# Dense gates: interleaved banks copied out in runs of four, scalings moved to ScalarE and VectorE

**Profiler page.** How to read it: one execution, slowest core, us unless ns; L and a number is a source line. 1 busy time by engine, 2 the same in 40 slices (tenths; PEclk the granted TensorE clock), 3 DMA queues, 4 the chain that set the end, 5 groups by cost and what they waited for, 6 DMA issues and landing times. The chain is left out here.

```text
span 4291.9 us, 59614 instructions
## 1 busy us (share of the span) xinstructions
PE 3913.8 (91%) x19690; PEld 3318.8 (77%) x19690; DVE 2998.7 (70%) x5177; ACT 1507.8 (35%) x2282; POOL 1304.5 (30%) x938
## 2 busy tenths in 40 slices
PE   8957899998889999999989588989978999999998
PEld 6756787766678888888867577877666888888887
DVE  3379433398878888888833784324987888888887
ACT  2141322226933333333321523221277333333333
POOL 0044111143533333333200441120444333333332
PEclk9979999999999999999999799999999999999999
DMA  3200221234798888888732003222347988888886
GB/s 119 70 11 0 94 83 64 79 117 132 191 328 294 300 295 297 299 294 300 238 100 70 11 1 108 79 74 73 122 140 220 318 300 295 296 300 295 300 293 215
DMA packets 475863, 774.15 MB, mean 180 GB/s; under 512 B 243152, under 2 KB 296144, under 8 KB 475472
## 3 DMA queue, kind: packets, MB, share of 16 engines
q1 hardware_dynamic: 402000, 504.00, 36.0%
q0 software_dynamic: 73728, 268.47, 18.7%
HBM read 708.14 MB, written 64.23 MB: 180 GB/s over the span
## 5 line engine op out<-in xcount | busy, mean ns | idle before, releaser
L2392 POOL DMA_INDIRECT exp_u_gathered<-in_peer_u,row_experts x256 | 400.1, 1563 | 1143.1 <-DVE exp_row_a L2497 1052.7
L126 PE MATMUL banks<-exp_v_hi,exp_w_hi 128*128 128x512 f32 x1536 | 609.9, 397 | 43.0 <-DVE exp_w_lo L2531 43.0
L127 PE MATMUL banks<-exp_v_hi,exp_w_lo 128*128 128x512 f32 x1536 | 602.8, 392 | 0.0
L128 PE MATMUL banks<-exp_v_lo,exp_w_hi 128*128 128x512 f32 x1536 | 600.6, 391 | 0.0
L126 PE MATMUL banks<-act_hi,exp_uT_hi 128*128 128x384 f32 x1568 | 533.6, 340 | 12.5 <-DVE exp_uT_lo L2492 12.5
L128 PE MATMUL banks<-act_lo,exp_uT_hi 128*128 128x384 f32 x1568 | 532.8, 340 | 0.0
L127 PE MATMUL banks<-act_hi,exp_uT_lo 128*128 128x384 f32 x1568 | 532.7, 340 | 0.0
L2454 ACT CAST exp_v_hi<-v_raw 128x1024 fp32r<-128x1024 f32 x256 | 267.6, 1045 | 410.2 <-PE banks L128 395.2
L2492 DVE TENSOR_TENSOR exp_uT_lo<-uT_raw,exp_uT_hi 128x1024 fp32r<-128x1024 f32 x200 | 244.9, 1225 | 232.7 <-ACT exp_uT_hi L2447 232.7
L126 PEld LDWEIGHTS banks<-exp_v_hi,exp_w_hi 128*128 128x128 f32 x1536 | 290.1, 189 | 128.7 <-DVE exp_w_lo L2531 68.9
L2505 DVE SCALAR_TENSOR_TENSOR residual<-v_gathered,exp_row_w,residual 128x1024 f32<-128x1024 f32 x256 | 328.3, 1282 | 15.6
(11 more groups left out here) (370 smaller groups left out, 7775.1 us busy)
## 6 DMA issues: line engine op xcount, KB each, us to landing
v_raw<-in_peer_v SPq DMA_DIRECT2D x256, 512.0 KB, 5.4
uT_raw<-in_peer_uT SPq DMA_DIRECT2D x200, 512.0 KB, 5.0
exp_gates<-dense_gates SPq DMA_DIRECT2D x256, 192.0 KB, 5.0
win_project_raw<-in_w_in SPq DMA_DIRECT2D x32, 1024.0 KB, 5.4
sel_early_u<-in_peer_uT SPq DMA_DIRECT2D x48, 512.0 KB, 3.6
dense_gates<-gate_block SPq DMA_DIRECT2D x6, 4096.0 KB, 20.8
cross_raw<-in_w_xkv SPq DMA_DIRECT2D x16, 1024.0 KB, 5.0
wpq_project_raw<-in_peer_wq SPq DMA_DIRECT2D x16, 1024.0 KB, 5.1
```

The costliest lines, as they stand in the source:

```text
L126: pe.matmul(out, lhs[0], rhs[0], start=first, stop=False)
L127: pe.matmul(out, lhs[1], rhs[0], start=False, stop=False)
L128: return pe.matmul(out, lhs[0], rhs[1], start=False, stop=last)
L2392: pool.indirect_dma_start(out, None, table, bass.IndirectOffsetOnAxis(SL.row_idx[:, slot:slot + 1], 0)).then_inc(done, 16)
```

**Old kernel.**

| | us |
|---|---|
| median of three timed runs | 4307.56 (4304.26 to 4316.2) |
| the profiled execution's own time | 4293.74 |
| span of the profiled execution | 4291.9 |
| TensorE busy | 3913.8 (91%) |
| VectorE busy | 2998.7 (70%) |
| ScalarE busy | 1507.8 (35%) |
| GpSimd busy | 1304.5 (30%) |
| VectorE, one-hots of the gate stage, 192 instructions | 294.4 |

**Task.**

```python
def peer_ffn(h, peer_wq, peer_keys, peer_u, peer_v):
    ...
    top_s, top_pos = lax.top_k(cand_s, PEER_TOPK)
    eidx = jnp.take_along_axis(cand_i, top_pos, axis=-1)
    gate = jax.nn.softmax(top_s, axis=-1)
    ...
    def block(args):
        xb, eb, gb = args
        u = peer_u[eb]
        a = jax.nn.gelu(jnp.einsum('thkd,td->thk', u, xb).astype(jnp.float32))
        wgt = (a * gb).astype(xb.dtype)
        return jnp.einsum('thk,thkd->td', wgt, peer_v[eb])
```

**Modification.**

- The scaling of groups 0, 1 and 2 is done by ScalarE. In group 3 VectorE does it within the compare: one instruction for the first keys, then four (one per token) that compare the second key with the iota and multiply by the gate. GpSimd has no work left in the stage.
- TensorE writes the product of token k of a group to every fourth element of the bank, starting at k, so that the four tokens are interleaved. ScalarE's copy reads the bank in order and writes runs of four adjacent elements, where it wrote single elements 64 apart.
- ScalarE's order in a round is: scale 0, copy 2 of the round before, scale 1, copy 3, scale 2, copies 0 and 1.
- The loads of the first two early expert tiles are issued ahead of the four loads for the expert stage.

```diff
     with Stage(nc, "gate") as st:
         oh = st.sb("one_hots", [P, NR, 2, SUB, P])
-        gh = st.sb("gated_one_hots", [P, NR, SUB, P])
+        gh = st.sb("gated_one_hots", [P, LAST, SUB, P])
...
         @b.vector
         def _(dve):
+            shape = [P, 2, SUB, P]
             with dve.Fori(0, DTOK // BATCH) as it:
                 for q in range(NR):
                     dve.wait_ge(mm, it * NR + q + 1)
-                    shape = [P, 2, SUB, P]
-                    dve.tensor_tensor(oh[:, q], SL.idx[:, :, bass.ds(first(it, q), SUB)][:, :, :, None].broadcast_to(shape),
-                                      res.iota[:, None, None, :].broadcast_to(shape), ALU.is_equal).then_inc(ok, 1)
-
-        @b.gpsimd
-        def _(pool):
-
-            with pool.Fori(0, DTOK // BATCH) as it:
-                for q in range(0, NR, 2):
-                    g = SL.g[:, bass.ds(first(it, q), SUB)][:, :, None].broadcast_to([P, SUB, P])
-                    pool.wait_ge(ok, it * NR + q + 1)
-                    pool.tensor_tensor(gh[:, q], oh[:, q, 1], g, ALU.mult).then_inc(gp, 1)
+                    keys = SL.idx[:, :, bass.ds(first(it, q), SUB)]
+                    if q < LAST:
+                        dve.tensor_tensor(oh[:, q], keys[:, :, :, None].broadcast_to(shape),
+                                          res.iota[:, None, None, :].broadcast_to(shape), ALU.is_equal).then_inc(ok, 1)
+                        continue
+                    dve.tensor_tensor(oh[:, q, 0], keys[:, 0, :, None].broadcast_to(shape[:1] + shape[2:]),
+                                      res.iota[:, None, :].broadcast_to(shape[:1] + shape[2:]), ALU.is_equal)
+                    for k in range(SUB):
+                        i = dve.tensor_scalar(oh[:, q, 1, k, :], res.iota[:], SL.idx[:, 1, bass.ds(first(it, q) + k, 1)],
+                                              SL.g[:, bass.ds(first(it, q) + k, 1)], ALU.is_equal, ALU.mult)
+                    i.then_inc(gv, 1)
...
-                    if q % 2 == 0:
-                        pe.wait_ge(gp, it * (NR // 2) + q // 2 + 1)
+                    if q < LAST:
+                        pe.wait_ge(ga, it * LAST + q + 1)
                     else:
-                        pe.wait_ge(ga, it * (NR // 2) + q // 2 + 1)
+                        pe.wait_ge(gv, it + 1)
                     pe.wait_ge(cp, it * NR + q + 1)
+                    four = PS[:, q, :].rearrange("p (i t) -> p i t", t=SUB)
                     for k in range(SUB):
-                        i = pe.matmul(PS[:, q, k * P:(k + 1) * P], gh[:, q, k, :], oh[:, q, 0, k, :],
+                        i = pe.matmul(four[:, :, k], gh[:, q, k, :] if q < LAST else oh[:, q, 1, k, :], oh[:, q, 0, k, :],
                                       start=True, stop=True)
...
-                    act.copy(gb[half][:, :, bass.ds(r * BATCH + q * SUB, SUB)].rearrange("p i t -> p t i"),
-                             PS[:, q, :].rearrange("p (t i) -> p t i", t=SUB)).then_inc(cp, 1)
+                    act.copy(gb[half][:, :, bass.ds(r * BATCH + q * SUB, SUB)],
+                             PS[:, q, :].rearrange("p (i t) -> p i t", t=SUB)).then_inc(cp, 1)
...
+                    gate(first_it, 0)
                     gate(first_it, 1)
-                    gate(first_it, 3)
                     act.wait_ge(so[half], 16 * pair + 16)
+                    gate(first_it, 2)
                     take_out(half, first_it, 0, (0, 1))
                     with act.Fori(1, PER) as r:
                         it = first_it + r
+                        gate(it, 0)
+                        take_out(half, it - 1, r - 1, (2,))
                         gate(it, 1)
-                        take_out(half, it - 1, r - 1, (2, 3))
-                        gate(it, 3)
+                        take_out(half, it - 1, r - 1, (3,))
+                        gate(it, 2)
                         take_out(half, it, r, (0, 1))
...
         @b.sync
         def _(sp):
+            def load(i, half):
+                sp.dma_start(pu[:, half], U[bass.ds(i * GROUP + EARLY_SEL * GROUP + GROUP - 1, 1)]
+                             .rearrange("a p k e -> (a p) k e")).then_inc(pu_in[half], 16)
+
+            load(0, 0)
+            load(1, 1)
             for half in range(2):
                 sp.sem_inc(so[half], 16)
                 sp.dma_start(SL.ur[:, half], U[half]).then_inc(ahead, 16)
                 sp.dma_start(SL.vr[:, half], V[half * P:(half + 1) * P, :]).then_inc(ahead, 16)
-
-            def load(i, half):
...
-            load(0, 0)
-            load(1, 1)
```

More of the change, by code:

```diff
@@ L2060, in gate_stage @@
     BATCH = SUB * NR
+    LAST = NR - 1
     NBLK = DTOK // BLK
@@ L2063, in gate_stage @@
         oh = st.sb("one_hots", [P, NR, 2, SUB, P])
-        gh = st.sb("gated_one_hots", [P, NR, SUB, P])
+        gh = st.sb("gated_one_hots", [P, LAST, SUB, P])
         gb = [st.sb("block", [P, P, BLK]), last_block]
         ok = st.sem("one_hots_ready")
-        gp = st.sem("gated_by_pool")
+        gv = st.sem("gated_by_vector")
         ga = st.sem("gated_by_scalar")
@@ L2135, in gate @@
             def gate(it, q):
-                act.wait_ge(ok, it * NR + q + 1)
+                act.wait_ge(ok, it * LAST + q + 1)
                 for k in range(SUB):
@@ L2168, in _ @@
         def _(sp):
[L2169 to L2172, removed]
             def load(i, half):
@@ L2179, in _ @@
             load(1, 1)
+            for half in range(2):
+                sp.sem_inc(so[half], 16)
+                sp.dma_start(SL.ur[:, half], U[half]).then_inc(ahead, 16)
+                sp.dma_start(SL.vr[:, half], V[half * P:(half + 1) * P, :]).then_inc(ahead, 16)
             def store_early(pair, half, more):
```

**Effect.** Change in run time: -1.0%.

| | before | after |
|---|---|---|
| median in the first comparison, us | 4311.88 (4304.26 to 4318.77, 4 runs) | 4256.26 (4246.97 to 4284.75, 4 runs) |
| ratio, 95% interval | | 0.9900 (0.9858 to 0.9943) |
| median in a second comparison, us | 4299.43 (4284.60 to 4317.66, 23 runs) | 4268.37 (4260.06 to 4274.30, 6 runs) |
| ratio, 95% interval | | 0.9925 (0.9902 to 0.9947) |
| span of the profiled execution, us | 4291.9 | 4282.5 |

The account below looks back on a forecast made before the run. It took ScalarE, VectorE and TensorE as nearly level bounds in the gate stage; 20 us from rounds, some 4 us twice at the starts and 3 us from the tail made about -31 us: 4276 us, range 4252 to 4350.

Parts of the forecast that it names:

- The start of the stage: Start of each gate stage: TensorE's wait for the early tile, now loaded first, shrinks by some 4 us, twice.
- The round: Sixteen tokens in the gate stage: 5.8 us, 0.4 us less than before, over 48 rounds 20 us.
- the tail: Gate stage: a shorter tail gives 3 us.
- The copy: ScalarE's bank copies in runs of four: nearly 586 ns each instead of 1073, four copies giving back 1.9 us a round.
- VectorE: Compares in a gate round: 1.23 us each with GpSimd quiet, four scaled ones 0.22 to 0.25 each, about 5.3 us altogether.
- TensorE's share: TensorE's work in a gate round: 5.3 us, as close to the 5.8 us taken for the round as ScalarE.
- The strongest rival: Gate matmuls writing every fourth element take half as long again: round 7.3 us, kernel near 4360; one chance in four.

**Why the prediction was right.**

The forecast was 31 us less. The second comparison measured about 32 us (4299.43 x 0.0075), and in the profiled executions the gate stages are together 32.2 us shorter. The first comparison's medians differed by 56 us; the other 24 us are not in the stages that were changed, since a second profiled execution of the changed kernel has the same stages (148.5 and 147.9 us) and a span shorter by 20.6 us. The changed kernel's medians, 4256.26 and 4268.37 us, lie 20 and 8 us below the 4276 us that were forecast, which is within that scatter.

The main cause, which accounts for 19.7 of the 32.2 us: before, two engines bounded a round of sixteen tokens at once, ScalarE with copies to single elements and VectorE with compares that GpSimd's scaling slowed, and the change relieves both. The other 12.6 us come from the start of each stage, where the early tile is loaded first. VectorE and GpSimd took turns, as these rows of the kernel before show (start, length in us):

```profile
1090.60 1.21 DVE L2091 TENSOR_TENSOR gate_one_hots<-slot_keys,iota 128x1024 f32<-128x1024 f32 x1
1090.85 1.86 POOL L2101 TENSOR_TENSOR gate_gated_one_hots<-gate_one_hots,slot_gates 128x512 f32<-128x512 f32 x1 [1.26 <-DVE gate_one_hots L2091]
1091.94 1.85 DVE L2091 TENSOR_TENSOR gate_one_hots<-slot_keys,iota 128x1024 f32<-128x1024 f32 x1
```

GpSimd's scaling ends 0.90 us after the compare that was running when it started (1092.71 after 1091.81), and the next compare ends 1.08 us after the scaling (1093.79). The compare after that, the next one during which a scaling starts, ends 1.13 us later. That makes 3.11 us for two groups, and ScalarE's four scalings and two copies took 3.12 us: the two bounds were level.

The runs show that faster copies alone bring little, and that moving the scalings to ScalarE without them costs time. With the copies in runs of four alone the kernel took 4295.42 us against 4299.43 (ratio 0.9990, interval 0.9969 to 1.0012), with ScalarE down to 73.5% busy and VectorE at 100%. With the scalings taken from GpSimd and the early loads put first, but the copies still to single elements, it took 4317.19 us in one run, and ScalarE was busy 98.8%. All parts together give 4268.37 us. By the two gate stages, in us: before 327.9; copies alone 323.8; loads first alone 316.5; all but the copies 352.2; all 295.6. The new split of the scalings was not run by itself. If the first two parts add up (327.9 - 4.1 - 11.4 = 312.4 us, an estimate), it is worth the last 16.8 us, given the faster copies.

Step by step:

- **The start of the stage.** The forecast took 4 us off each layer because the early tile is now loaded first. It was 6.7 and 5.9 us: TensorE's first matmul comes 3.6 us after the first compare, where it came 10.25 and 9.5 us after it. With the order of the loads changed alone the two stages lost 11.4 us and the kernel had a ratio of 0.9966. This term was sized too small by about 4.6 us in all (12.6 against 8).
- **The round.** The forecast took 0.4 us off each of 48 rounds, and 3 us off the tail, 23 us in all. From the first matmul to the first cast of the expert stage the layers lost 9.4 and 10.2 us, 19.7 us in all. From the first gelu of layer 1 to the last (20 rounds) a round took 6.28 us before and takes 5.94 us now, so 0.34 us less. The 6.2 us that the forecast started from are a little low, since it counted these gelus among the scalings and copies. So this term was a little too large and the term of the start too small, and it is luck that they nearly cancel.
- **The copy.** It was taken to cost as much as one to adjacent elements, 586 ns; it costs 587 ns (1073 before). The Trainium skill ("SBUF — State Buffer", Door 1: The DMA port swizzle) says that consecutive accesses within one 16-byte line run at full bandwidth and that each step to a new line pays; four fp32 values are such a line, and the measured pair 1073 and 587 ns agrees.
- **VectorE.** The compare was taken at 1.23 us without GpSimd's work; it takes 1.215 to 1.228 us. The four scaled compares were taken at 0.22 to 0.25 us each; they take 1.11 us for four, 0.28 each. This term was sized too small, but that cost nothing, as VectorE is busy only 86.7 us of 100.
- **TensorE's share.** The forecast took TensorE at 5.3 us a round, nearly level with ScalarE at 5.6, and so put the round at 5.8. Where nothing holds TensorE up, two groups with their early product take 2.43 us, so its own bound is 4.86 us, and the steady round of 5.41 us is ScalarE's alone.
- **The interleaved write.** The strongest rival was that TensorE is slowed when it writes every fourth element of a bank. It isn't: the median is 275 ns in both layouts, and sixteen records that nothing holds up take 1.95 us before and after (rows below, in this order). The Trainium skill ("PSUM — Partial Sum Buffer", Specifications) says that a non-contiguous pattern slows matmuls significantly; these fp32 matmuls show none of it, and here the measurement decides.

```profile
1118.11 1.95 PE L2115 MATMUL banks<-gate_one_hots,gate_gated_one_hots 128*128 128x128 f32 x16
1017.63 1.95 PE L2117 MATMUL banks<-gate_one_hots,gate_gated_one_hots 128*128 128x128 f32 x16
```

Where the round stands, by ScalarE's timeline, before and after the change:

```profile
1101.28 1.28 ACT L2139 ACTIVATE gate_gated_one_hots<-gate_one_hots,slot_gates 128x128 f32<-128x128 f32 x4
...
1107.52 1.28 ACT L2139 ACTIVATE gate_gated_one_hots<-gate_one_hots,slot_gates 128x128 f32<-128x128 f32 x4
```

```profile
1089.46 1.29 ACT L2141 ACTIVATE gate_gated_one_hots<-gate_one_hots,slot_gates 128x128 f32<-128x128 f32 x4
1090.64 1.06 ACT L2148 COPY last_gates<-banks 128x512 f32 x2
1091.58 1.30 ACT L2141 ACTIVATE gate_gated_one_hots<-gate_one_hots,slot_gates 128x128 f32<-128x128 f32 x4
1092.76 0.59 ACT L2148 COPY last_gates<-banks 128x512 f32 x1
1093.23 1.30 ACT L2141 ACTIVATE gate_gated_one_hots<-gate_one_hots,slot_gates 128x128 f32<-128x128 f32 x4
1094.41 0.59 ACT L2148 COPY last_gates<-banks 128x512 f32 x1
1094.87 1.31 ACT L2141 ACTIVATE gate_gated_one_hots<-gate_one_hots,slot_gates 128x128 f32<-128x128 f32 x4
```

A steady round is 1094.87 - 1089.46 = 5.41 us, against 6.24 us before (1107.52 - 1101.28, from one group of scalings to the next but one), and ScalarE has no gap in it. That is 0.83 us less, more than twice the 0.34 us of the average. Part of it is given back where a block of 64 tokens ends, once in four rounds (timeline after):

```profile
1104.47 0.49 ACT L2170 ACTIVATE gate_early_a<-banks 128x384 f32<-128x384 f32 x1
...
1104.99 3.61 ACT L2141 ACTIVATE gate_gated_one_hots<-gate_one_hots,slot_gates 128x128 f32<-128x128 f32 x12
...
1106.40 3.24 PE L2117 MATMUL banks<-gate_one_hots,gate_gated_one_hots 128*128 128x128 f32 x16 [1.96 <-ACT gate_gated_one_hots L2141]
```

There ScalarE empties the last banks, does the gelu and only then the scalings of the next block, and TensorE has nothing for 1.96 us. Four steady rounds would be 21.6 us, but from one gelu to the next it is 23.1 and 24.7 us in turn (they start at 1056.7, 1081.3, 1104.5 and 1129.1). In the longer blocks TensorE's granted clock also falls to its lower level for a while after the wait, and the sixteen matmuls above take 3.24 us instead of 1.95:

```profile
core 0: us, PE busy (x) PEld busy (x) DVE busy (x) ACT busy (x) POOL busy (x), PEclk, DMA share, GB/s
1108.00:1110.00 2.00, 2.00 (x9) 1.77 (x9) 1.14 (x2) 1.40 (x5) 0.00 (x0) 0.50 0.84 217
```

A wait of 1.82 us at 1083.1 was not followed by such a fall, and what decides it stays open. Before, a block took 24.9 us as a rule, four steady rounds. The 5.8 us of the forecast lie between the steady round of 5.41 and the average of 5.94, and this loss at the block ends was not named in it.

**What to carry to other kernels.**

Where two engines are nearly full in a stage, work out the round of each after the change, and expect little from relieving one: the copies alone moved the gate stages by 4 us, everything together by 32. Give a copy out of a bank an output in runs of four fp32 elements, if the matmul can be made to write so; here that cut 1073 ns to 587 and cost TensorE nothing. Where VectorE and GpSimd both work on SBUF in a loop, look whether each instruction's end hangs on the other engine's. Before comparing totals, compare the changed stage in both traces, since other stages of one kernel can differ by 20 us between executions.

**What the runs showed of the hardware that was not expected.**

- The compare on VectorE and the scaling on GpSimd did not run side by side: whichever started second ended a fixed time after the end of the other. In the kernel before, 92 of the 192 compares start while GpSimd scales, and each ends 1.08 us after the scaling does, while a compare by itself takes 1.21 to 1.23 us. 92 of the 96 scalings start during a compare and end 0.90 us after it, while one by itself takes 1.04 us. The longer times in the profile (compares of up to 2.06 us, scalings of 1.86 us) are these waits.
- The same holds in a stage that the change doesn't touch, and goes with much of the scatter between executions. The VectorE instruction of line 1129 takes 0.68 us by itself, and wherever GpSimd's mask is running when it starts, it ends 0.54 to 0.55 us after the mask, in all six profiled executions. The delta rule's stage comes in two kinds. In five of its twelve passes (two layers, six executions) this line's 24 instructions take 23.3 to 23.5 us in all and the stage 157.2 to 157.8 us; in the other seven they take 33.9 to 34.1 us and the stage 171.4 to 173.9 us. The span without the gate stages is 3956.8 us in the one execution with both layers short, 3962.7 to 3965.6 us in the three with one short, and 3986.9 and 3990.1 us in the two with none. What picks the kind in an execution was not tried and stays open.
